# Seven block products for eight in 72 units of an up-projection

**Profile.** How to read it: one execution, slowest core, us unless ns; L and a number is a source line. 1 busy time by engine, 2 the same in 40 slices (tenths; PEclk the granted TensorE clock), 3 DMA queues, 4 the chain that set the end, 5 groups by cost and what they waited for, 6 DMA issues and landing times.

```text
span 2410.7 us, 42074 instructions
## 1 busy us (share of the span) xinstructions
PE 2322.7 (96%) x18402; PEld 2195.1 (91%) x18402; DVE 984.0 (41%) x1643; ACT 770.0 (32%) x1069; POOL 160.9 (7%) x133
## 2 busy tenths in 40 slices
PE   5999999999999999999999999999799899999998
PEld 4999999989899999999999999999644499999998
DVE  5222232487652322327452322327466553222325
ACT  4221212367442121225442122125444533212122
POOL 0100000000011010000001000010000101001010
PEclk9999999999999999999999999999899999999999
DMA  8332343212332433332533434224599532222221
GB/s 344 154 122 97 153 157 136 89 48 97 140 146 83 158 120 108 140 140 72 218 139 110 158 140 157 72 75 161 195 363 417 205 139 82 88 88 82 78 78 66
DMA packets 64554, 338.38 MB, mean 140 GB/s; under 512 B 8051, under 2 KB 12275, under 8 KB 34931
## 3 DMA queue, kind: packets, MB, share of 16 engines
q1 hardware_dynamic: 61426, 330.97, 36.3%
q10 hardware_dynamic: 2944, 4.72, 0.5%
HBM read 328.44 MB, written 7.23 MB: 139 GB/s over the span
## 4 chain that ended last, share of the span: by engine, by line
PE 86%; DVE 9%; ACT 3%; issue 2%; DMA 0%; POOL 0%; ACTq 0%; DVEq 0%; SPq 0%; POOLq 0%
PE ps L506 46%; PE ps L509 23%; PE ps L518 3%; PE ps L519 3%; PE ps L520 3%; PE ps L481 2%; DVE w_lo L1406 1%; PE ps L779 1%; DVE xc L1695 1%; PE ps L811 1%; PE ps L798 1%; PE ps L745 1%; PE ps L766 1%; ACT w_hi L897 1%; PE ps L756 1%
## 5 line engine op out<-in xcount | busy, mean ns | idle before, releaser
L506 PE MATMUL ps<-hh_hi,w_hi 128*128 128x288 f32 x2912 | 816.2, 295 | 1.6 <-DVE w_lo L1406 1.6
L506 PE MATMUL ps<-hh_lo,w_hi 128*128 128x288 f32 x2912 | 816.1, 295 | 0.0
L509 PE MATMUL ps<-hh_hi,w_lo 128*128 128x288 f32 x2912 | 617.1, 292 | 0.0
L506 PEld LDWEIGHTS ps<-hh_hi,w_hi 128*128 128x128 f32 x2912 | 546.2, 188 | 5.4 <-issue 3.3
L506 PEld LDWEIGHTS ps<-hh_lo,w_hi 128*128 128x128 f32 x2912 | 546.5, 188 | 0.4
L1406 DVE TENSOR_TENSOR w_lo<-raw,w_hi 128x2048 fp32r<-128x2048 f32 x164 | 375.9, 2292 | 304.6 <-ACT w_hi L897 281.7
L509 PEld LDWEIGHTS ps<-hh_hi,w_lo 128*128 128x128 f32 x2912 | 466.5, 188 | 0.0
L506 PE MATMUL ps<-h_lo,w_hi 128*128 128x288 f32 x1536 | 430.7, 295 | 0.0
L506 PE MATMUL ps<-h_hi,w_hi 128*128 128x288 f32 x1536 | 429.9, 295 | 0.7 <-DVE x L1586 0.7
L897 ACT ACTIVATE w_hi<-raw 128x2048 fp32r<-128x2048 f32 x159 | 303.4, 1908 | 332.0 <-PE ps L509 317.8
L509 PE MATMUL ps<-h_hi,w_lo 128*128 128x288 f32 x1536 | 325.6, 292 | 0.0
(11 more groups left out here) (226 smaller groups left out, 1958.7 us busy)
## 6 DMA issues: line engine op xcount, KB each, us to landing
raw<-in_w_gu SPq DMA_DIRECT2D x88, 1024.0 KB, 4.8
ada<-in_ada_w SPq DMA_DIRECT2D x76, 1024.0 KB, 10.7
raw<-in_w_d SPq DMA_DIRECT2D x32, 1024.0 KB, 4.8
kr<-in_k_cache SPq DMA_DIRECT2D x64, 512.0 KB, 7.1
vr<-in_v_cache SPq DMA_DIRECT2D x60, 512.0 KB, 10.8
raw<-in_w_d SPq DMA_DIRECT2D x16, 768.0 KB, 4.3
raw<-in_w_in SPq DMA_DIRECT2D x8, 1024.0 KB, 5.3
raw<-in_w_kv SPq DMA_DIRECT2D x8, 1024.0 KB, 4.9
```

Source lines behind the costliest of these rows:

```text
L506: pe.matmul(ps[:, 2 * s + n, 0:TH], whi, r[:, k, TH * n:TH * n + TH], start=(k == 0 and r is rhs_hi), stop=False)
L509: mm = pe.matmul(ps[:, 2 * s + n, 0:TH], wlo, rhs_hi[:, k, TH * n:TH * n + TH], start=False, stop=(k == k_tiles - 1))
```

**Starting point.**

| | us |
|---|---|
| median of 3 runs | 2413.03 |
| lowest, highest | 2412.5, 2414.21 |
| span of the profiled execution | 2410.7 |
| PE busy in it | 2322.7 |
| DVE, ACT, POOL busy in it | 984.0, 770.0, 160.9 |

**Computes.**

```python
def swiglu(h, w_gu, w_d):
    gu = h @ w_gu
    g, u = gu[..., :D_FF], gu[..., D_FF:]
    return (jax.nn.silu(g) * u) @ w_d
# hh = modulate(x, norm_g, mod[shift], mod[scale]);  x = x + 0.5 * gate * swiglu(hh, ...)
```

**Patch.** In each feed-forward block the chunks become 4, 6, 6 and 6 units. The first four units stay as they were. The other 18, 72 in the whole kernel, become **fast units**: the unit's weights are seen as a 2 x 2 matrix of blocks (gate or up columns, by first or last four k), the activations as a 2 x 2 matrix (first or last four k, by column half), and the eight block products are replaced by the seven of the Strassen-Winograd scheme. Each product is 4 k x 3 = 12 matmuls of 288 columns, so a unit has 84.

- Weights: DVE forms four sums of blocks, S1 = A21 + A22, S2 = S1 - A11 (both in `s12`), S3 = A11 - A21 and S4 = A12 - S2 (in place in `raw`), 512 columns each (`sums_123`, `sum_4`). The operands are split in five pieces (a11, s12, a12, s34, a22), 3584 columns where it was 2048; ACT makes the high and DVE the low parts. They lie in both `w_hi` buffers, eight slots of 512 columns.
- Activations: four blocks (t1 to t4) are combined once per norm (`turned_sum`, `turned_hi`, `turned_low`, 1152 columns an operation). For that ACT writes the normed values unrounded as well (`norm_whole`), 16 more activations a norm and one for the samples.
- Results: products accumulate in one bank (0 or 2 by turns), bank 1 and bank 3. After product 0 ACT copies its bank to bank 1 (`f_seed`) and after product 1 bank 3 to SBUF (`p5`); DVE adds bank and `p5` into bank 3 after product 2 (`f_u4`) and into `c22` after product 4 (`f_c22`). Silu and multiplication go by column halves. The low part of h is formed by POOL, as before.
- The down stages are four a block with k = 4, 6, 6, 6: the same matmuls, four units more a block, so the plan has 180 units. Their h lies in `hn_hi`, `hn_lo`; a split takes only the columns in use (1024 or 1536).
- `ada_w` groups, except those at the six norms with a burst and the first two, are loaded and multiplied in two halves of 16 calls, at two units (`PART_UNITS`); in a fast unit before product 0. The two state outputs are issued by ACT at the end of the RG-LRU stage, no longer by SP.

The diff, cut to its core (`high_*` and `low_*` of the other pieces are like the one shown):

```diff
+PART_UNITS = {2: (2, 3), 3: (8, 12), 4: (16, 20), 5: (24, 28), 6: (31, 34), 9: (54, 58), 10: (62, 66), 11: (70, 74),
+              12: (78, 82), 15: (100, 105), 16: (110, 115), 17: (120, 126)}
         for c, tiles in enumerate(CHUNKS):
-            stage("up", tiles, src=w_gu[2 * layer + which], row=first)
+            stage("fast" if c else "up", tiles, src=w_gu[2 * layer + which], row=first)
             count["h"] += tiles
-                 last=(layer == 1 and which == 1 and c == 2))
+                 last=(layer == 1 and which == 1 and c == 3), narrow=True, then_fast=(c < 3), turn_b=(c == 0))
...
+        def operands(w, i):
+            at = 512 * i
+            return w[at // 2048][:, :, :].rearrange("p k n -> p (k n)")[:, at % 2048:at % 2048 + 1024]
+        def quarter(j, m, half):
+            return raw[j][:, :].rearrange("p (k m c) -> p k m c", m=2, c=P)[:, 4 * half:4 * half + 4, m, :]
...
+            def fast_unit(u, f, first):
+                def product(i, fresh=False):
+                    out = ps[:, (2 if u % 2 else 0) if PRODUCT_BANK[i] is None else PRODUCT_BANK[i], 0:TH]
+                    whi, wlo = operand(w_hi, i, u), operand(w_lo, i, u)
+                    for k in range(4):
+                        high, low = bx[:, PRODUCT_B[i] + k, 0:TH], bx[:, PRODUCT_B[i] + k, TH:T]
+                        cols = slice(P * k, P * k + P)
+                        pe.matmul(out, whi[:, cols], high, start=(fresh and k == 0), stop=False,
+                                  skip_group_check=not fresh)
+                        pe.matmul(out, whi[:, cols], low, start=False, stop=False, skip_group_check=not fresh)
+                        mm = pe.matmul(out, wlo[:, cols], high, start=False, stop=(k == 3),
+                                       skip_group_check=not fresh)
+                    return mm
+                if u in PARTS:
+                    ada_part(*PARTS[u])
+                turned = 4 * (f // 18)
+                pe.wait_ge(sems["fl_a11"], f + 1)
+                if first:
+                    pe.wait_ge(sems["s0_free"], u + CREDITS["s0_free"])
+                else:
+                    pe.wait_ge(sems["s1_free"], u - 1 + CREDITS["s1_free"])
+                product(0, fresh=True).then_inc(sems["f_prod"], 1)
+                pe.wait_ge(sems["fl_s12"], f + 1)
+                if first:
+                    pe.wait_ge(sems["s1_free"], u + CREDITS["s1_free"])
+                else:
+                    pe.wait_ge(sems["s0_free"], u + CREDITS["s0_free"])
+                if f % 18 == 0:
+                    pe.wait_ge(sems["t_lo"], turned + 2)
+                product(1, fresh=True).then_inc(sems["f_prod"], 1)
+                pe.wait_ge(sems["f_seed"], f + 1)
+                product(2).then_inc(sems["f_prod"], 1)
+                pe.wait_ge(sems["fl_a12"], f + 1)
+                product(3).then_inc(sems["f_prod"], 1)
+                if u in TURNS:
+                    ada_turn(TURNS[u])
+                pe.wait_ge(sems["fl_s34"], f + 1)
+                pe.wait_ge(sems["f_u4"], f + 1)
+                if f % 18 == 0:
+                    pe.wait_ge(sems["t_lo"], turned + 4)
+                product(4).then_inc(sems["f_prod"], 1)
+                product(5).then_inc(sems["out0_full"], 1)
+                pe.wait_ge(sems["fl_a22"], f + 1)
+                pe.wait_ge(sems["f_c22"], f + 1)
+                product(6).then_inc(sems["w_done"], 1)
...
+            def high_a11(u, f, first):
+                act.wait_ge(sems[f"raw_full{u % 2}"], 16 * (u // 2 + 1))
+                if first:
+                    act.wait_ge(sems["w_done"], u - 1 + CREDITS["w_done"])
+                else:
+                    used(f - 1, 1)
+                act.activation(operand(w_hi, 0).rearrange("p (k c) -> p k c", c=P), quarter(u % 2, 0, 0), ACT.Copy)\
+                   .then_inc(sems["fh_a11"], 1)
...
+            def norm_whole(s, n, k):
+                i = 8 * n + k
+                wide = PB if n else TH
+                act.activation(bxf[:, (20 if n else 8) + k, TH:TH + wide], ring[i % 4][:, 0:wide], ACT.Identity,
+                               bias=mods[:, s["sh"] + k, 0:1]).then_inc(sems["norm_bf"], 1)
...
+                if s["kind"] == "fast":
+                    def fast_high(m):
+                        act.wait_ge(sems["s1_free"], u0 + m + 1 + CREDITS["s1_free"])
+                        act.activation(hn_hi[:, m, :], hf[m % 2][:, :], ACT.Copy).then_inc(sems["h_hi"], 1)
+                    high_s34(u0, s["fast"], True)
+                    high_a22(u0, s["fast"], True)
+                    for m in range(s["units"]):
+                        u, f, more = u0 + m, s["fast"] + m, m + 1 < s["units"]
+                        bank = 2 if u % 2 else 0
+                        if m:
+                            fast_high(m - 1)
+                        act.wait_ge(sems["f_prod"], 5 * f + 1)
+                        if m == 0:
+                            act.wait_ge(sems["s0_free"], u + CREDITS["s0_free"])
+                        act.activation(ps[:, 1, 0:TH], ps[:, bank, 0:TH], ACT.Copy).then_inc(sems["f_seed"], 1)
+                        if u in TURNS:
+                            ada_rows(TURNS[u])
+                        if more:
+                            high_a11(u + 1, f + 1, False)
+                        act.wait_ge(sems["f_prod"], 5 * f + 2)
+                        act.wait_ge(sems["s1_free"], u + CREDITS["s1_free"])
+                        act.activation(p5, ps[:, 3, 0:TH], ACT.Copy).then_inc(sems["f_p5"], 1)
+                        if more:
+                            high_a22(u + 1, f + 1, False)
+                            high_s12(u + 1, f + 1, False)
+                        act.wait_ge(sems["f_prod"], 5 * f + 4)
+                        act.activation(gate1, ps[:, 1, 0:TH], ACT.Silu).then_inc(sems["f_gate1"], 1)
+                        if more:
+                            high_a12(u + 1, f + 1, False)
+                        else:
+                            split_unit(((u + 1) // 2, u + 1), 0)
+                        act.wait_ge(sems["out0_full"], u + 1)
+                        act.activation(gate2, ps[:, 3, 0:TH], ACT.Silu).then_inc(sems["s0_free"], 1)
+                        if more:
+                            high_s34(u + 1, f + 1, False)
+                    fast_high(s["units"] - 1)
                 if s["kind"] == "down":
                     if "loaded" in s:
                         act.wait_ge(sems["v_used"], N_PAGES * DEC_BATCH)
...
+            def sums_123(u, f):
+                j = u % 2
+                s1, s2 = [s12[:, 512 * i:512 * i + 512].rearrange("p (k c) -> p k c", c=P) for i in range(2)]
+                dve.wait_ge(sems[f"raw_full{j}"], 16 * (u // 2 + 1))
+                dve.tensor_tensor(s1, quarter(j, 1, 0), quarter(j, 1, 1), ALU.add).then_inc(sems["f_sum"], 1)
+                dve.wait_ge(sems["f_sum"], 4 * f + 1)
+                dve.tensor_tensor(s2, s1, quarter(j, 0, 0), ALU.subtract).then_inc(sems["f_sum"], 1)
+                dve.tensor_tensor(quarter(j, 1, 0), quarter(j, 0, 0), quarter(j, 1, 0), ALU.subtract)\
+                   .then_inc(sems["f_sum"], 1)
+            def sum_4(u, f):
+                j = u % 2
+                s2 = s12[:, 512:1024].rearrange("p (k c) -> p k c", c=P)
+                dve.wait_ge(sems["f_sum"], 4 * f + 3)
+                dve.tensor_tensor(quarter(j, 0, 1), quarter(j, 0, 1), s2, ALU.subtract).then_inc(sems["f_sum"], 1)
...
+            def turned_low(n, name):
+                dve.wait_ge(sems["t_hi"], n)
+                row = TURNED[name]
+                dve.tensor_tensor(four(bx, row, True), four(bxf, row, True), four(bx, row, False).bitcast(F32),
+                                  ALU.subtract).then_inc(sems["t_lo"], 1)
...
+                                ada_bias(TURNS[u])
+                if s["kind"] == "fast":
+                    def product_first(m):
+                        u, f = u0 + m, s["fast"] + m
+                        dve.wait_ge(sems["w_done"], u + 1 + CREDITS["w_done"])
+                        dve.wait_ge(sems["f_gate1"], f + 1)
+                        dve.tensor_tensor(hf[m % 2][:, 0:TH], gate1, ps[:, 2 if u % 2 else 0, 0:TH], ALU.mult)\
+                           .then_inc(sems["s1_free"], 1)
+                    def product_second(m):
+                        u, f = u0 + m, s["fast"] + m
+                        dve.wait_ge(sems["h_lo"], h0 + m - 1 + CREDITS["h_lo"])
+                        dve.wait_ge(sems["f_c22"], f + 1)
+                        dve.wait_ge(sems["s0_free"], u + 1 + CREDITS["s0_free"])
+                        dve.tensor_tensor(hf[m % 2][:, TH:T], gate2, c22, ALU.mult)
+                    for m in range(s["units"]):
+                        u, f, more = u0 + m, s["fast"] + m, m + 1 < s["units"]
+                        bank = 2 if u % 2 else 0
+                        if m:
+                            product_first(m - 1)
```

(51 more changed lines are left out.)

440 lines of the change are left out of this document (309 added, 131 removed).

**Predicted.** PE was taken to bound the kernel. Span: 2410.7 - 113.8 (matmuls) + 3.5 (chunk transitions) + 6.0 (norms) + 2.5 (bursts) = 2308.9 us; median 2311, own range 2303 to 2321, 8-in-10 range 2300 to 2343.

**After the run.** The edit saved 3.7% of the run time.

The changed kernel takes 2325.4 us in the median of four runs (2323.83 to 2326.35), beside 2413.47 for the kernel before (2412.5 to 2414.21) on the same chip: a ratio of 0.9634, 95% interval 0.9621 to 0.9648. The span of its profiled execution is 2323.3 us. The forecast was 2311, its own range 2303 to 2321: the direction, the size and the cause are as forecast, and 14.4 us of the gain are missing (87.4 of span in place of 101.8).

The account below looks back on a forecast made before the run.

Parts of the forecast that it names:

- What bounds the kernel: Feed-forward stages: PE bounds, so each dropped matmul gives back its whole pace; 864 x 0.1317 = -113.8 us.
- DVE keeps up: Fast units: DVE's 8.5 us of work and 1.2 of port hold fit in 11.06 us; nothing late.
- its schedule: DVE's order laid out for a fast unit: f_u4 ends at 5.96 with the port hold, PE wants it at 6.32.
- the lock: DVE and POOL exclude each other in fast units; h_lo makes DVE 1.24 us late, but hidden: taken 0, bounds 0 to 24.
- No rival: DVE late, 2335 (0.19); cheap transitions, 2299 (0.08); product-start price, 2361 (0.07); DVE bound, 2560 (0.03); matmul time returning, about 2400 (0.03).
- a unit's load: Fast unit's weights are wanted 11 us after being asked for, landing takes 4.8: hidden, bounds 0 to 5 us.
- The norms of blocks 2 and 4: ACT's extra activations delay DVE's split of unit 1: +2.3 us each, within +6.0 for all norms.
- The two smaller terms: Norm delay at unit 1 of block 1, +0.5 us, and in block 3 behind the key/value stage, +0.9 us.
- The wait at k = 3 of the 4-row down stage: After the plain chunk, h's low part comes 0.88 us late: +3.5 us for four blocks, bounds 2 and 6.
- The pace: 0.1317 us a matmul, fast unit 11.06 us; no price for the product's matmul sequence, bounds 0 to +0.01 each.
- The down stages have the same matmuls.: Down stages were given no change of matmul pace.
- Bursts: Twelve ada_w groups cut in two give 12 more entries and exits at 0.21: +2.5 us, bounds 0 to 5.

Follow-up runs that it names:

- pool_small: Changed kernel with POOL forming only 8 of 576 columns of h's low part in each block's second and third fast chunks: 2325.96 us.
- lo_by_dve: Changed kernel with DVE instead of POOL forming the low part of h in the fast units: 2326.55 us.
- norm_order_and_low: Changed kernel with ACT's norm work reordered in blocks 1, 2, 4, and DVE forming h's low part for each up stage's last plain unit: 2322.13 us.
- Order: Kernel before, with plain units' six matmuls per k reordered as in a product, one column half after the other: 2426.63 us, ratio 1.0056.
- Quiet: Changed kernel with DVE's sums and weight low parts cut to 8 columns in each block's second and third fast chunks: 2325.3 us.

**Why the prediction was right, and where 14 us went.**

**Right.** What bounds the kernel (PE, each dropped matmul at its full pace); that DVE keeps up; its schedule to within 0.02 us at `f_u4` and 0.41 of slack there where I had 0.36; the lock, in size (S1 1.92, POOL 1.63) and in being hidden, which pool_small and lo_by_dve show. The Trainium skill says in "SBUF — State Buffer", § SBUF: two separate sides, that whichever of the two starts first keeps the shared port pair for the whole instruction and the other fully blocks. Both rows agree: POOL, 1.44 long alone, took 1.63 behind L1714, then S1 took 1.92 behind POOL. No rival came true: PE waits nowhere for `f_u4` or `c22`. PE and ACT never wait for a unit's load; DVE does in two places, 0.91 and 0.27 us, which the prediction had as hidden, and norm_order_and_low shows how such a wait reaches PE. The norms of blocks 2 and 4 cost as forecast: PE waited 0.64 before and 2.18 plus two more restarts of 0.24 after, +2.0 against +2.3, though in three places and not in one at unit 1. The two smaller terms came as well: PE waited 0.42 at unit 1 of block 1, where it had not waited before (+0.5 forecast), and behind the key/value stage the wait of 0.61 became 1.46 (+0.9 forecast). The wait at k = 3 of the 4-row down stage is 0.26, 0.67, 0.68 and 0.68, against 0.88 forecast; with a restart of 0.24 it is just that, 3.3 us against 3.5.

**Mis-sized.**
- *The pace* (0.1317, with "so I take no price for that"). A fast unit takes 11.13, not 11.06: **5.0 us** over 72. I had averaged over plain units in which two column halves are interleaved, and read the changed order's price as rounding of the last digit. The bound that I gave (0 to +0.01) held the true +0.0009; the value taken was its lower end. Order shows that the order alone is enough for this where the operands lay before. It doesn't show that the order is what does it here: in the kernel after, plain units that multiply the same `bx` in the order of before run at 0.1322, and a product's matmuls at 0.1323. So the place of the operands is a rival that stands, by these rows the stronger one, and the two do not add up.
- *"The down stages have the same matmuls."* They do, in the same order, and they too run slower: four units of 6 rows would take 37.9 us at the pace of before and take 38.23, the 4-row stage 25.27 and now 26.37, of which wait and restart explain 0.9. That makes 1.2 in block 4, from which these figures are, and **4.8 us** if the others are like it. The operands lie elsewhere (`hn_hi`, `hn_lo`). That is not special to the down stages: stages whose operands kept their names slowed as much (0.1316 to 0.1328 behind the attention), and they too lie elsewhere. Place is what these stages have in common; it wasn't tried by itself, and this cause is open. Quiet left DVE's splits and additions in the down stages as they were, so it doesn't settle them.
- *Bursts.* Half a burst costs 2.08 us (13.21 less 11.13), forecast was 2.0: about **1.8 us** if all 24 halves are like it.
- *Stages that nothing was said about.* RG-LRU, query and attention are 2.3 us longer. The dearer pace is part of it (0.1320 to 0.1328 in the RG-LRU units, 0.1316 to 0.1328 in those behind the attention); the rest wasn't taken apart.

5.0 + 4.8 + 1.8 + 2.3 = 13.9 of 14.4. All four are differences of the two timelines. For the first, order shows a sufficient cause in the old layout; none of them has an experiment that singles its cause out in the new one.

**What to carry to other kernels.**

Take a pace from the very order of matmuls that the changed kernel will have, over whole units and for each buffer, and allow some tenths of a per cent if buffers move, also for stages that the change leaves alone: the average of another order and place was 0.7% off, and 0.7% of 2229 us at PE is 16, more than all the hand-overs that I had priced. A wait of PE costs more than its entry in the list, so several short waits are worth gathering into one or moving off; look for them first in the other engines' order (what an engine could do later stands ahead of what PE is waiting for). When a wait is taken away, look at what the same engines wait for next: here DVE came earlier and met a load, and PE's results stood behind it.

**What was not expected of the hardware.**

- The pace of 288-column matmuls moves by about 1% with things that leave their size alone. In the kernel before it is 0.130 or 0.133 by turns, as the units alternate between the weight buffers, where four matmuls in a row share a high tile; it is 0.1327 in the same kernel with one column half's three matmuls behind the other's. In the kernel after the first order gives 0.1322 to 0.1328, by stage, with most buffers in another place.
- A wait of TensorE for 0.30 us cost 0.54 in the place shown (0.53 on average of 39): 0.16 of the surplus is the written length of a matmul beyond the pace, from whose end the wait is counted, and the second matmul follows 0.07 late.
- With 256 columns the pace within a product is 0.1177, with 288 0.1323: 0.460 and 0.459 ns a column at a granted clock of 1.00, the level of 2.4 GHz, so 1.10 cycles for each column and nothing seen beside it.
- VectorE's 52 us of work in 66, nearly all of it reads of SBUF, could be cut to 17 without moving TensorE's pace by more than 0.4%.
